# Spreading the head norms' factors over the channels: high and low parts in one operand, one product of 64 rows instead of two of 128

## The chip, the core and the metric

The kernel runs on one core of one Trainium2 chip. The metric is the device time of one execution in microseconds (us), less is better. The core has TensorE (matmuls; PE in the profile, its weight loads PEld), VectorE (DVE), ScalarE (ACT), GpSimd (POOL) and SyncE (SP, which issues the DMAs). Each works through its own list of instructions in order; the engines meet at semaphores.

## The reference, cut to what matters

Three transformer layers on 512 tokens of 1024 channels: a first block (feed-forward, mixed sliding-window attention and gated linear attention, feed-forward, gated embedding) and two layers of a second block (differential attention, then attention over selected keys, each followed by an MLP). What the change touches is the norm over the channels of one head, which is taken of queries, keys and outputs:

```python
def rms_norm(x, g=None):
    xf = x.astype(jnp.float32)
    y = xf * lax.rsqrt(jnp.mean(xf * xf, axis=-1, keepdims=True) + NORM_EPS)
    if g is not None:
        y = y * g.astype(jnp.float32)
    return y.astype(x.dtype)
...
    q = apply_partial_rope(rms_norm(q.reshape(B, S, 2 * H, d), q_g), cos, sin) * (d ** -0.5)
    k = apply_partial_rope(rms_norm(k.reshape(B, S, 2 * H, d), k_g), cos, sin)
```

Here d is 64: the 128 channels of one tile are two heads, and each head and token has one factor, the reciprocal root of the mean square.

## The kernel before

Activations lie with channels on the 128 partitions and the 512 tokens along the row, so a tile is 128x512. Weights come in blocks of 256 columns (`load`, on SP). fp32 accuracy is got from the faster type fp32r by splitting each operand in two: ScalarE rounds a block to its high part (`hi`, line 254), VectorE subtracts to get the low part (`lo`, line 262), and each product is made of three matmuls (`mm3`: high by high, high by low, low by high), all through the helper `mm`, line 596. A block of 256 output columns over 1024 input channels (`blk`) is 48 such matmuls of 128x512; `tok_blk` makes tokens the output rows and has matmuls of 128x256.

The order on each engine is written out by hand. TensorE's small steps of the norms are put between the matmuls of the blocks by `after` and `mid` callbacks, which run after an input tile k or a token tile t.

The norms of heads run in eight groups, listed in the table `GN`: "gq" (5 tiles, queries and key of the first block), "gla" (4), "dq" (8), "dk" (8), "sub" (8), "cq" (2), "kx" (1) and "sk" (8): 44 tiles. Each group goes so:

- `gn_stat` (TensorE): the squares times a 0/1 matrix `sel` of 32 columns give the mean square of each head and token, in four column groups of the array, in bank 4.
- ScalarE takes the root into `rs_sq`: heads on 16 partitions of each group of 32, one group of 32 for each 128 tokens.
- `gn_rsqrt` (VectorE): the reciprocal (line 1832); four copies of 16x128 (line 1834) lay the factors out as 16 rows by 512 tokens in `rs_wide`, which is half of `buf_d`; a cast of all 128 partitions gives the high part `rs_hi` (line 1836), a subtraction the low part `rs_lo` (line 1729). `rs_clear` (line 1828) zeroes `rs_wide` beforehand, since only 16 of its rows are written.
- `gn_step` (TensorE), once for each tile: `spread`, a 0/1 matrix of 128x128 with one column for each channel, is the stationary operand, and two matmuls, with `rs_hi` and `rs_lo` as the moving operands, copy each head's factor to the head's 64 channels in PSUM.
- `gn_scale` (VectorE): the tile is multiplied by the spread factors and the gain.

The spreading products are placed so: "gq" one behind each token tile of the blocks of `gv`; "gla" two in a row, then one and one inside the output projection; "dq" one behind input tiles 2 to 5 of two blocks; "dk" one behind each token tile of two blocks; "sub" three in a row ahead of the output projection and one behind each of its first five input tiles; "cq" behind input tiles 6 and 7 of a narrow block; "kx" one inside a block; "sk" four times two in a row inside the value blocks. In the second layer of the second block the dots of the index heads (`dots`, fp32 products of 64 rows, queries and keys of one head) stand in the blocks in the same way, as do the rotations (`rope_turn`, `rotate`: one fp32 product of 128x128 by 512).

`rs_hi` lies where `ssq` lies, the sum of squares of the big norms, which TensorE reads in `stats`.

Of the kernel before, what the change touches and what calls it, by code (L numbers as in the profile page):

```python
# [14 lines left out]
F32 = mybir.dt.float32  # L15
# [4 lines left out]
ALU = mybir.AluOpType  # L20
# [34 lines left out]
def constants():  # L55
# [11 lines left out]
    spread[np.arange(KT * P) // HD, np.arange(KT * P)] = 1  # L67
# [53 lines left out]
def program(nc, io, out):  # L121
# [3 lines left out]
    with ctx:  # L125
# [44 lines left out]
        rs_lo = nc.alloc_sbuf_tensor_at("rs_lo", [P, S], F32R, offset=buf_d_at)  # L170
        rs_wide = buf_d[:, 1, :]
# [422 lines left out]
        def _(pe):  # L594
# [105 lines left out]
            def gn_step(name, i, rope=False):  # L700

                idx = GN[name]["tiles"][i][2]
                if i == 0:
                    pe.wait_ge(*use(name, "_rs", 1))
                if (name, i) == ("sk", 0):
                    pe.wait_ge(sem("dot_relu"), 24)
                before = use(name, "_nrm", i - 1)
                if before[1] > 0:
                    pe.wait_ge(*before)
                dst = spread_bank(i)  # L710
                mm(dst, spread[:, idx * P:(idx + 1) * P], rs_hi[:], True, False)
                mm(dst, spread[:, idx * P:(idx + 1) * P], rs_lo[:], False, True).then_inc(use(name, "_bc")[0], 1)
                if rope and i >= 1:
                    rotate(i - 1)
# [1004 lines left out]
        def _(dve):  # L1719
# [107 lines left out]
            def rs_clear():  # L1827
                link(dve.memset(rs_wide, 0.0))

            def gn_rsqrt(name):  # L1830
                dve.wait_ge(*use(name, "_rms", 1))
                link(dve.reciprocal(rs_sq[:], rs_sq[:]))
                for n in range(NT):
                    last = dve.tensor_copy(rs_wide[0:16, n * P:(n + 1) * P], rs_sq[32 * n:32 * n + 16, :])
                link(last)
                link(dve.tensor_copy(rs_hi[:], rs_wide))
                tt(rs_lo[:], rs_wide, rs_hi[:].bitcast(F32), ALU.subtract).then_inc(use(name, "_rs")[0], 1)
# [114 lines left out]
            rs_clear()  # L1952
# [24 lines left out]
            stt(buf_c[:], buf_a[:], -1.0, buf_a[:], ALU.mult, ALU.max).then_inc(sem("gate_abs"), 1)  # L1977
            gn_rsqrt("gq")
# [140 lines left out]
            rs_clear()  # L2119
            rs_clear()  # L2120
# [39 lines left out]
            c = at["diff"]  # L2160
            rs_clear()
            stats(4)
# [95 lines left out]
            c = at["dsa"]  # L2258
            rs_clear()
            stats(6)  # L2260
# [264 lines left out]
```

## Time and profile before

| | |
|---|---|
| median of 3 runs | 2367.93 us (2367.92 to 2369.07) |
| the profiled execution | 2366.88 us |
| its span, first to last instruction | 2364.9 us |
| TensorE matmuls busy | 2282.6 us (97%), 11712 of them |
| TensorE weight loads busy | 1848.5 us (78%) |
| VectorE busy | 1241.8 us (53%) |
| ScalarE busy | 777.5 us (33%) |
| GpSimd busy | 154.7 us (7%) |
| mean granted TensorE clock | 0.989 of full speed |

A matmul's duration reaches from its start to its modelled end; matmuls follow each other before the one ahead has ended, so the distance from start to start tells what one costs in a full stream. An fp32 product is recorded as two instructions, an fp32r product as one; both are written f32 in the rows. In a timeline, a square bracket has the idle time of the engine before an instruction and who ended it. A shape 64*128 is the part of the array in use, rows by columns.

### The profile page before, as it was taken

To read this page: it belongs to the slowest core of one execution; us is meant where nothing else is said; L and a number is where in the kernel's file an instruction comes from. 1 tells how busy PE (TensorE), PEld (TensorE's weight loads), DVE (VectorE), ACT (ScalarE), POOL (GpSimd) and SP (SyncE) were. 2 spreads that over 40 slices of the span, in tenths; PEclk is the share of its full clock that TensorE was granted. 3 is DMA by queue.
4 is the path that set the end of the run, shared out by engine and by line. 5 is a ranking of instruction groups with operands and counts; after the bars stand their busy time and mean duration, and the time that the engine had idled before them with its cause. 6 is when DMAs were issued, how large, how long until landed. Compare 5 with 4: busy or idle time off the path is not lost.

```text
span 2364.9 us, 28586 instructions
## 1 busy us (share of the span) xinstructions
PE 2282.6 (97%) x11712; PEld 1848.5 (78%) x11712; DVE 1241.8 (53%) x1470; ACT 777.5 (33%) x1009; POOL 154.7 (7%) x109
## 2 busy tenths in 40 slices
PE   6999999989999999999998999999999989999998
PEld 5888888867788887887875788888876858888887
DVE  5434346577544345475557553444557763544443
ACT  3222234335322323353227321222334574222221
POOL 2000001030100100030000100000100301000000
PEclk9999999999999999999989999999999999999999
DMA  4332322220232322233330123232232201323221
GB/s 145 100 96 89 107 80 90 91 75 19 69 101 97 99 89 89 84 101 101 90 90 1 54 92 97 95 107 89 76 110 77 67 19 54 106 90 100 96 89 71
DMA packets 192321, 200.55 MB, mean 85 GB/s; under 512 B 6178, under 2 KB 187520, under 8 KB 192226
## 3 DMA queue, kind: packets, MB, share of 16 engines
q1 hardware_dynamic: 192226, 199.22, 26.7%
q8 instruction: 68, 1.11, 0.2%
q14 instruction: 27, 0.22, 0.0%
HBM read 191.93 MB, written 2.10 MB: 82 GB/s over the span
## 4 chain that ended last, share of the span: by engine, by line
PE 87%; DVE 8%; ACT 2%; issue 1%; SPq 0%; DMA 0%; POOL 0%; DVEq 0%; ACTq 0%
PE psum L596 86%; DVE w_lo L262 1%; DVE sm L2191 1%; ACT w_hi L254 1%; ACT free_h L1284 1%; DVE h_lo L1732 1%; DVE arena L1729 0%; PE psum L1050 0%; DVE free_x L1729 0%; DVE free_h L1732 0%; ACT arena L1284 0%; DVE buf_a L1729 0%; DVE sm L2040 0%; DMA arena<-arena 0%; DVE free_x L2296 0%
## 5 line engine op out<-in xcount | busy, mean ns | idle before, releaser
L596 PE MATMUL psum<-xg_lo,w_hi 128*128 128x512 f32 x1568 | 609.4, 391 | 2.8 <-DVE xg_lo L1729 1.6
L596 PE MATMUL psum<-xg_hi,w_hi 128*128 128x512 f32 x1520 | 597.0, 393 | 3.0 <-DVE w_lo L262 2.6
L596 PE MATMUL psum<-xg_hi,w_lo 128*128 128x512 f32 x1520 | 593.7, 391 | 0.0
L254 ACT ACTIVATE w_hi<-w_raw 128x2048 fp32r<-128x2048 f32 (+1 forms) x183 | 348.1, 1902 | 488.9 <-PE psum L596 488.9
L262 DVE TENSOR_TENSOR w_lo<-w_raw,w_hi 128x2048 fp32r<-128x2048 f32 (+1 forms) x179 | 410.0, 2291 | 163.8 <-ACT w_hi L254 163.4
L596 PE MATMUL psum<-h_hi,w_hi 128*128 128x512 f32 x1144 | 451.9, 395 | 4.4 <-DVE w_lo L262 2.5
L596 PE MATMUL psum<-h_hi,w_lo 128*128 128x512 f32 x1144 | 445.7, 390 | 0.0
L596 PE MATMUL psum<-h_lo,w_hi 128*128 128x512 f32 x1144 | 445.6, 390 | 0.0
L596 PEld LDWEIGHTS psum<-xg_lo,w_hi 128*128 128x128 f32 x1568 | 295.4, 189 | 66.3 <-issue 3.2
L596 PEld LDWEIGHTS psum<-xg_hi,w_hi 128*128 128x128 f32 x1520 | 286.9, 189 | 67.8 <-issue 6.1
L596 PEld LDWEIGHTS psum<-xg_hi,w_lo 128*128 128x128 f32 x1520 | 286.7, 189 | 60.2
L596 PEld LDWEIGHTS psum<-h_hi,w_hi 128*128 128x128 f32 x1144 | 214.7, 188 | 61.9 <-issue 11.5
L596 PEld LDWEIGHTS psum<-h_hi,w_lo 128*128 128x128 f32 x1144 | 214.7, 188 | 45.2
L596 PEld LDWEIGHTS psum<-h_lo,w_hi 128*128 128x128 f32 x1144 | 214.8, 188 | 44.8 <-issue 1.4
L1732 DVE SCALAR_TENSOR_TENSOR x_res<-psum,x_res 128x512 f32<-128x512 f32 x136 | 87.7, 686 | 306.9 <-PE psum L596 306.9
L1729 DVE TENSOR_TENSOR buf_b<-psum,rstd 128x512 f32<-128x512 f32 x108 | 69.6, 686 | 195.2 <-PE psum L596 195.2
L1284 ACT ACTIVATE xg_hi<-buf_d 128x1024 f32 (+1 forms) x32 | 34.0, 1062 | 265.7 <-DVE buf_d L1732 265.7
L1284 ACT ACTIVATE h_hi<-buf_d 128x1024 f32 (+1 forms) x22 | 23.3, 1061 | 198.7 <-DVE buf_d L1729 198.7
L2435 POOL TENSOR_TENSOR ssq<-ssq,sq 128x512 f32<-128x512 f32 x48 | 75.3, 1569 | 150.3 <-ACT sq L1284 146.2
L2432 POOL TENSOR_TENSOR ssq<-sq 128x512 f32<-128x512 f32 x8 | 11.0, 1370 | 1121.0 <-ACT sq L1284 1121.0
L596 PE MATMUL psum<-w_hi,h_hi 128*128 128x256 f32 x256 | 76.1, 297 | 0.0
L596 PE MATMUL psum<-w_lo,h_hi 128*128 128x256 f32 x256 | 72.7, 284 | 0.0
(293 smaller groups left out, 2143.9 us busy)
## 6 DMA issues: line engine op xcount, KB each, us to landing
w_raw<-in_mlp_w SPq DMA_DIRECT2D x64, 1024.0 KB, 5.3
w_raw<-in_ffn_w_gate SPq DMA_DIRECT2D x22, 1024.0 KB, 5.3
w_raw<-in_ffn_w_up SPq DMA_DIRECT2D x22, 1024.0 KB, 5.3
w_raw<-in_ffn_w_down SPq DMA_DIRECT2D x16, 1024.0 KB, 5.1
w_raw<-in_diff_w_in SPq DMA_DIRECT2D x12, 1024.0 KB, 5.1
w_raw<-in_w_in SPq DMA_DIRECT2D x9, 1024.0 KB, 5.1
w_raw<-in_dsa_w_in SPq DMA_DIRECT2D x9, 1024.0 KB, 5.3
w_raw<-in_ffn_w_down SPq DMA_DIRECT2D x8, 768.0 KB, 4.5
```

The source lines that it names most:

```text
L254: e.activation(w_hi[:, c % 2, 0:n], w_raw[:, c % 2, 0:n], ACT.Copy).then_inc(sem("hi_done"), 1)
L262: e.tensor_tensor(w_lo[:, c % 2, 0:n], w_raw[:, c % 2, 0:n], w_hi[:, c % 2, 0:n].bitcast(F32), ALU.subtract).then_inc(sem("lo_done"), 1)
L596: return pe.matmul(out, lhsT, rhs, start=start, stop=stop)
L1284: return act.activation(out_, in_, f, **kw)
L1729: return dve.tensor_tensor(o, x, y, op)
L1732: return dve.scalar_tensor_tensor(out=o, in0=x, scalar=s_, in1=y, op0=op0, op1=op1)
L2191: ins = dve.tensor_reduce(sm[:, so:so + 2], psum[:, b:b + 2, 0:w], AX.X, ALU.max, negate=True)
L2432: ins = pool.tensor_tensor(dst, sq[:, 0, :], sq[:, 1, :], ALU.add)
L2435: ins = pool.tensor_tensor(dst, dst, sq[:, t % 2, :], ALU.add)
```

## The change

`spread` gets its 16 rows of ones a second time, from row 32 on. `rs_hi` now holds the high parts in rows 0 to 15 and the low parts in rows 32 to 47, with zeros between, and one matmul of 64 rows (0 to 63) adds the two while it spreads them. `gn_rsqrt` splits first, on `rs_sq` (128 columns), into the two halves of `rs_part`, and lays out both with 8 copies. `rs_clear` zeroes 64 rows of `rs_hi` instead of 128 rows of `rs_wide`, and is called three times instead of five: in "mix" directly ahead of the factors of "gq", in "diff" and "dsa" behind `stats`, since `rs_hi` shares its place with `ssq`; the two calls ahead of "gla" are gone.

```diff
--- before.py
+++ after.py
@@ -64,7 +64,9 @@
     sel[:, 2, 14:16] = 1 / 256
     c["c_sel"] = sel.reshape(P, -1)
     spread = np.zeros((P, KT * P), np.float32)
-    spread[np.arange(KT * P) // HD, np.arange(KT * P)] = 1
+
+    for r0 in (0, 32):
+        spread[r0 + np.arange(KT * P) // HD, np.arange(KT * P)] = 1
     c["c_spread"] = spread
     rot = np.zeros((P, P), np.float32)
     for h0 in (0, HD):
@@ -167,8 +169,7 @@
         ssq = alias("ssq", [P, S], F32, 4 * KB + S * 4)
         sq = alias("sq", [P, 2, S], F32, 4 * KB + 2 * S * 4)
         rs_hi = alias("rs_hi", [P, S], F32R, 4 * KB + S * 4)
-        rs_lo = nc.alloc_sbuf_tensor_at("rs_lo", [P, S], F32R, offset=buf_d_at)
-        rs_wide = buf_d[:, 1, :]
+        rs_part = nc.alloc_sbuf_tensor_at("rs_part", [P, 2, P], F32R, offset=buf_d_at)
         rs_sq = sb("rs_sq", [P, P])
         cos_t = sb("cos_t", [P, S])
         sin_t = sb("sin_t", [P, S])
@@ -708,8 +709,7 @@
                 if before[1] > 0:
                     pe.wait_ge(*before)
                 dst = spread_bank(i)
-                mm(dst, spread[:, idx * P:(idx + 1) * P], rs_hi[:], True, False)
-                mm(dst, spread[:, idx * P:(idx + 1) * P], rs_lo[:], False, True).then_inc(use(name, "_bc")[0], 1)
+                mm(dst, spread[0:64, idx * P:(idx + 1) * P], rs_hi[0:64, :]).then_inc(use(name, "_bc")[0], 1)
                 if rope and i >= 1:
                     rotate(i - 1)
 
@@ -1825,16 +1825,18 @@
                         between(g)
 
             def rs_clear():
-                link(dve.memset(rs_wide, 0.0))
+                link(dve.memset(rs_hi[0:64, :].bitcast(F32), 0.0))
 
             def gn_rsqrt(name):
                 dve.wait_ge(*use(name, "_rms", 1))
                 link(dve.reciprocal(rs_sq[:], rs_sq[:]))
+                link(dve.tensor_copy(rs_part[:, 0, :], rs_sq[:]))
+                link(tt(rs_part[:, 1, :], rs_sq[:], rs_part[:, 0, :].bitcast(F32), ALU.subtract))
                 for n in range(NT):
-                    last = dve.tensor_copy(rs_wide[0:16, n * P:(n + 1) * P], rs_sq[32 * n:32 * n + 16, :])
-                link(last)
-                link(dve.tensor_copy(rs_hi[:], rs_wide))
-                tt(rs_lo[:], rs_wide, rs_hi[:].bitcast(F32), ALU.subtract).then_inc(use(name, "_rs")[0], 1)
+                    for part in range(2):
+                        last = dve.tensor_copy(rs_hi[32 * part:32 * part + 16, n * P:(n + 1) * P],
+                                               rs_part[32 * n:32 * n + 16, part, :])
+                last.then_inc(use(name, "_rs")[0], 1)
 
             def gn_scale(name, i):
                 z, o, idx, g = GN[name]["tiles"][i]
@@ -1949,7 +1951,6 @@
 
 
             c = at["mix"]
-            rs_clear()
             stats(1)
             for i in range(2):
                 evac_scaled(c + i, aq[:, 2 * i:2 * i + 2, :])
@@ -1975,6 +1976,7 @@
             dve.wait_ge(sem("gate_read"), 1)
             ts(buf_b[:], buf_a[:], 0.0, None, ALU.min)
             stt(buf_c[:], buf_a[:], -1.0, buf_a[:], ALU.mult, ALU.max).then_inc(sem("gate_abs"), 1)
+            rs_clear()
             gn_rsqrt("gq")
             dve.wait_ge(sem("gate_ln"), 1)
             link(tt(buf_b[:], buf_b[:], buf_c[:], ALU.subtract))
@@ -2116,8 +2118,6 @@
                 if h % 2:
                     dve.wait_ge(*use("gla", "_sq", h // 2 + 1))
                 stt(gla_o[:, h, :], bank[4 + h], gains[:, G_GLA:G_GLA + 1], gog[:, h, :], ALU.mult, ALU.mult).then_inc(sem("gla_oc"), 1)
-            rs_clear()
-            rs_clear()
             gn_split("gla", h_hi, h_lo)
             for i in range(4):
                 residual(at["wout1"], i, 1.0, 2)
@@ -2158,8 +2158,8 @@
 
 
             c = at["diff"]
+            stats(4)
             rs_clear()
-            stats(4)
             for i in range(4):
                 evac_scaled(c + i, q2[:, 2 * i:2 * i + 2, :])
                 lo(dve, c + 2 + i)
@@ -2256,8 +2256,8 @@
 
 
             c = at["dsa"]
+            stats(6)
             rs_clear()
-            stats(6)
 
             def halves(n, v):
                 return v.rearrange("p (a k) -> p a k", a=2) if n == 3 else v
```

On TensorE, inside the second block of "dq", from one spreading product to the next, before:

```order
L596 MATMUL psum<-rs_hi,spread 128x512
L596 MATMUL psum<-rs_lo,spread 128x512
L596 MATMUL psum<-h_hi,w_hi 128x512
L596 MATMUL psum<-h_lo,w_hi 128x512
L596 MATMUL psum<-h_hi,w_lo 128x512
L596 MATMUL psum<-h_hi,w_hi 128x512
L596 MATMUL psum<-h_lo,w_hi 128x512
L596 MATMUL psum<-h_hi,w_lo 128x512
```

and now:

```order
L597 MATMUL psum<-rs_hi,spread 128x512
L597 MATMUL psum<-h_hi,w_hi 128x512
L597 MATMUL psum<-h_lo,w_hi 128x512
L597 MATMUL psum<-h_hi,w_lo 128x512
L597 MATMUL psum<-h_hi,w_hi 128x512
L597 MATMUL psum<-h_lo,w_hi 128x512
L597 MATMUL psum<-h_hi,w_lo 128x512
```

One of the two spreading products is gone; the weight products (h_hi, h_lo are the activations there) stand as before. In the built program the product that stays uses a tile of 64 rows by 128 columns of the array; those around it use 128 by 128.

On VectorE, the factors of "gq", between the gate's absolute value (buf_c) and the gate's difference (buf_b), before:

```order
L1732 SCALAR_TENSOR_TENSOR buf_c<-buf_a 128x1024
L1832 RECIPROCAL rs_sq<-rs_sq 128x128
L1834 COPY buf_d<-rs_sq 16x128 x4
L1836 CAST rs_hi<-buf_d 128x512
L1729 TENSOR_TENSOR rs_lo<-buf_d,rs_hi 128x512
L1729 TENSOR_TENSOR buf_b<-buf_b,buf_c 128x1024
```

and now:

```order
L1732 SCALAR_TENSOR_TENSOR buf_c<-buf_a 128x1024
L1828 MEMSET rs_hi 64x512
L1832 RECIPROCAL rs_sq<-rs_sq 128x128
L1833 CAST rs_part<-rs_sq 128x128
L1729 TENSOR_TENSOR rs_part<-rs_sq,rs_part 128x128
L1837 COPY rs_hi<-rs_part 16x128 x8
L1729 TENSOR_TENSOR buf_b<-buf_b,buf_c 128x1024
```

The clear has moved here from ahead of the norm's reciprocals; split and layout have changed places, and four copies have become eight.

## Rows read from the trace of the kernel before

**Rows 1.** Which lines hold the chain that ended last (the page, part 4)

```profile
PE psum L596 86%; DVE w_lo L262 1%; DVE sm L2191 1%; ACT w_hi L254 1%; ACT free_h L1284 1%; DVE h_lo L1732 1%; DVE arena L1729 0%; PE psum L1050 0%; DVE free_x L1729 0%; DVE free_h L1732 0%; ACT arena L1284 0%; DVE buf_a L1729 0%; DVE sm L2040 0%; DMA arena<-arena 0%; DVE free_x L2296 0%
```

**Rows 2.** The chain in order of time: start us, us, what, number of instructions

```profile
482.81 0.70 DVE buf_b L1729
...
1109.67 107.34 PE psum L596 x702
...
1814.12 26.31 PE psum L596 x208
```

**Rows 3.** Timeline of TensorE in "dq": start us, us, engine, line, operation, out<-in, shapes

```profile
1143.01 0.40 PE L596 MATMUL psum<-h_hi,w_lo 128*128 128x512 f32 x1
1143.24 0.39 PE L596 MATMUL psum<-rs_hi,spread 128*128 128x512 f32 x1
1143.47 0.39 PE L596 MATMUL psum<-rs_lo,spread 128*128 128x512 f32 x1
1143.71 0.39 PE L596 MATMUL psum<-h_hi,w_hi 128*128 128x512 f32 x1
1143.93 0.39 PE L596 MATMUL psum<-h_lo,w_hi 128*128 128x512 f32 x1
```

**Rows 4.** Groups of instructions: count | busy us, mean ns | idle before

```profile
L596 PE MATMUL psum<-rs_hi,spread 128*128 128x512 f32 x44 | 18.8, 428 | 5.7 <-DVE rs_lo L1729 5.7
```

**Rows 5.** Timeline around two dots of 64 rows, matmuls and weight loads (PEld)

```profile
1782.57 0.40 PE L596 MATMUL psum<-h_hi,w_lo 128*128 128x512 f32 x1
...
1782.89 1.13 PE L596 MATMUL psum<-arena 64*128 64x512 f32 x4
...
1783.95 0.19 PEld L596 LDWEIGHTS psum<-h_hi,w_hi 128*128 128x128 f32 x1 [0.76 <-issue]
1783.95 0.50 PE L596 MATMUL psum<-h_hi,w_hi 128*128 128x512 f32 x1
...
1784.29 0.39 PE L596 MATMUL psum<-h_lo,w_hi 128*128 128x512 f32 x1
```

**Rows 6.** Timeline of TensorE around one fp32 rotation of 128 rows

```profile
1162.92 0.40 PE L596 MATMUL psum<-h_hi,w_lo 128*128 128x512 f32 x1
1163.15 1.02 PE L596 MATMUL psum<-buf_a,rot 128*128 128x512 f32 x2
...
1164.25 0.40 PE L596 MATMUL psum<-h_lo,w_hi 128*128 128x512 f32 x1
```

**Rows 7.** Groups of VectorE, the nearest in size to the new steps among them

```profile
L1834 DVE COPY buf_d<-rs_sq 16x128 f32<-16x128 f32 x32 | 6.9, 216 | 0.6
...
L1729 DVE TENSOR_TENSOR rs_lo<-buf_d,rs_hi 128x512 fp32r<-128x512 f32 x8 | 5.5, 692 | 0.3
...
L1836 DVE CAST rs_hi<-buf_d 128x512 fp32r<-128x512 f32 x8 | 3.4, 428 | 0.3
...
L1828 DVE MEMSET buf_d<- 128x512 f32 x5 | 2.4, 485 | 0.4 <-ACT rs_sq L1284 0.2
...
L1729 DVE TENSOR_TENSOR free_x<-free_x,mask_bf 128x128 f32<-128x128 f32 x3 | 0.9, 292 | 0.1
...
L1938 DVE CAST ident_bf<-ident 128x128 bf16<-128x128 f32 x1 | 0.2, 217 | 0.0
```

**Rows 8.** Timelines of TensorE where it waits for factors: "sub", "cq", "sk"

```profile
1305.27 0.50 PE L596 MATMUL psum<-rs_hi,spread 128*128 128x512 f32 x1 [3.60 <-DVE rs_lo L1729]
...
1734.78 0.50 PE L596 MATMUL psum<-rs_hi,spread 128*128 128x512 f32 x1 [0.26 <-DVE rs_lo L1729]
...
1814.12 0.63 PE L596 MATMUL psum<-rs_hi,spread 128*128 128x512 f32 x1 [1.82 <-DVE rs_lo L1729]
1814.54 0.63 PE L596 MATMUL psum<-rs_lo,spread 128*128 128x512 f32 x1
```

**Rows 9.** Timelines of VectorE behind the factors of "gq" and in "dsa"

```profile
464.90 1.23 DVE L1729 TENSOR_TENSOR buf_b<-buf_b,buf_c 128x1024 f32<-128x1024 f32 x1 [0.60 <-ACT buf_c L1284]
...
1730.45 0.69 DVE L1729 TENSOR_TENSOR arena<-psum,rstd 128x512 f32<-128x512 f32 x1 [3.80 <-PE psum L596]
```

## The prediction

> **What bounds the kernel now.** I read the chain that ended last first: 86% of the span stands on TensorE's matmuls of line 596 [rows 1], so a matmul taken out or a gap put in counts almost everywhere. Then the chain in order of time, to see in which stretches this holds at the eight places with spreading products [rows 2]: TensorE carries it through the query norms of the first layer up to 482.8 us, where VectorE takes over; through all of "dq" and "dk" (107 us in one piece); and through the "sk" products. The same is so at "gla", "sub" and "kx". Of the 44 tiles one product (the fifth of "gq", after 482.8) lies off the chain. Last the timelines, for the distance from start to start, since durations of matmuls overlap: one 128x512 product takes 0.39 us, but the next starts 0.23 us after it [rows 3].
>
> **What the change removes on TensorE.** Each of the 44 tiles had two products, the first of them in [rows 4]. The second starts 0.23 after the first and the next weight product 0.24 after it [rows 3]: the second costs 0.235 us where TensorE is full, 44 x 0.235 = 10.3 us if nothing came in its place.
>
> **What it adds on TensorE.** The one product that stays has 64 rows of weights instead of 128, and stands between products of 128 rows. The trace has this step for another product: the dots of the index heads, 64*128, inside the same stream of 128-row products. There the next group starts 0.32 after the last 128-row product instead of 0.23, and on the way back the first 128-row product takes 0.50 instead of 0.39 and the one behind it starts 0.34 later [rows 5]. From 1782.57 to 1784.29 are 1.72 us. In them are two plain distances (0.46) and one fp32 product in each half of the array, side by side. What an fp32 product of 512 columns takes without a change of shape is seen at the rotation: 1162.92 to 1164.25 are 1.33, less 0.46 is 0.87 [rows 6]. So going to 64 rows and back costs 1.72 - 0.46 - 0.87 = 0.39 us. The weight load is no longer under the product before it, on either side.
>
> The Trainium skill, TensorEngine Tiling (Array Packing), section Key Properties, says that changing the tiling mode, unlike changing the tile, drains TensorE. The rows of the dots agree with it, at 0.39 us for both ways; the built change has such a mode change wherever its product has 128-row neighbours. Without such a drain, and with the product's time unchanged, the sum would be that of the first rival below.
>
> **How often.** A lone product pays 0.39 and saves 0.235: +0.155. On the chain these are 4 of "gq", 2 of "gla", 8 of "dq", 8 of "dk", 5 of "sub", 1 of "kx": 28. Two products in a row pay once and save twice: 0.39 - 0.47 = -0.08; these are 1 pair of "gla" and 3 of "sk". 28 x 0.155 - 4 x 0.08 = 4.34 - 0.32 = **+4.0 us**. The remaining 7 tiles (3 of "sub", 2 of "cq", 2 of "sk") stand behind waits, and 1 is off the chain; 28 + 8 + 7 + 1 = 44.
>
> Ends for the price of the round trip: below, only the shifts of the starts, 0.09 on the way in and 0.11 on the way out, 0.20 in all, if the exposed loads cost nothing; above, the whole previous product and a whole load shown on each side, 2 x (0.40 - 0.23 + 0.19) = 0.72 (a weight load takes 0.19, [rows 5]). I take 0.39, since the dots have the same tile shape and the same neighbours; what differs is that they are fp32 and two at a time.
>
> **The factors on VectorE.** Before, after the reciprocal: 4 copies of 0.216, a cast of 0.428, a subtraction of 0.692: 1.98 us. After: a cast of 128 columns (nearest: 0.217), a subtraction of 128 columns (0.292), 8 copies of 0.216: 2.24 us [rows 7]. With one more link and the distance of copies, which is some 0.01 over their length, **+0.3 us** until the factors are ready. This counts where TensorE waits for them, at three places [rows 8]:
> - "sub": +0.3. The second tile's factors now wait for two products instead of four, at least -0.47, of which VectorE's scaling of the first tile, which stands before the second's, takes a part back: -0.4. Net -0.1.
> - "cq": +0.3, two products less (-0.47), one way out and one in (0.2 + 0.2): +0.2.
> - "sk", at the lower of the two clock levels (starts 0.43 apart): +0.3, two products less (-0.85), the way out at that clock (0.2 to 0.4): -0.2.
>
> Together -0.1, with ends -1.0 (the waits turn out hidden) and +0.9 (they pass in full and nothing is given back).
>
> **The clears.** Five memsets of 0.485 [rows 7] become three. The two ahead of "gla" go from VectorE before its factors; but TensorE did not wait for those factors, so nothing is gained. In "diff" and "dsa" the clear moves behind the reciprocals of the norm: it now delays the scaled copies and the low part of the weights by 0.5, and behind these VectorE idles 3.80, waiting for TensorE's next block (in "dsa" [rows 9]; "diff" is built alike): hidden; uncovered it would be 0.5 each. In "gq" the clear and the longer factors add 0.8 to VectorE at 461; 0.60 of this is its wait for ScalarE [rows 9], the rest falls in later waits for TensorE, since the chain stays on TensorE up to 482.8. Queued behind are the scan, the scaled gk and a low part that no TensorE wait needs so early. No wait is added; SP, POOL and ScalarE do the same as before.
>
> **Sum.** +4.0 - 0.1 = +3.9 us. The profiled execution took 2366.88 (span 2364.9), so 2370.8 by its own time; it was 1.05 under the median of the three runs, 2367.93. Against the median: **2371.8 us**, +0.16%. What the measurement can tell from no change is about 0.2%, 4.7 us: 2363.2 to 2372.7. With x for the round trip the whole sum is 32x - 8.6, so it crosses that line at x = 0.42.
>
> **Rivals.**
> 1. The product of 64 rows costs no more than any other: the fp32r form or the half array at position 0 flows without a gap. Then 42 products on the chain are saved (28, the 8 of the pairs, 6 of the 7 behind waits), -9.9, and the three waits give +0.9: -9.0, **2358.9**. For it: nothing in the trace shows an fp32r product of 64 rows. Against it: every row of a 64-row group among 128-row ones shows the gap, and the tile shape is all that sets that group's edges apart from the rotation's. The Trainium skill, TensorE: Matmul & The Clock Gate, section Why this matters for your kernels, says that a single product of few contraction rows takes as long as one of 128; alone, that would give this rival's time, and the drain is what speaks against it here. Chance 0.10.
> 2. Half the price, because a single one-pass product hides one way: x = 0.20, sum -2.2, **2365.7**. For it: each way is an effect by itself, about 0.2 each. With it goes the case that VectorE's or ScalarE's waits absorb the added time. Chance 0.15.
> 3. Slower: the round trip is dearer for this product than for the dots. These keep the array for four instructions, so part of the next load may be under them; one product of 0.21 us covers less. The place is the 28 lone products; it decides from x = 0.42. At x = 0.50 the sum is +7.4, **2375.3**; at the upper end 0.72 it is +14.4. For it: the row of the dots is near that line, only 0.03 below. Against it: a shape change can hardly cost more than what lies open behind the dots, where the last of the group has no successor of its shape either. Chance 0.27.
>
> **How the numbers follow.** Forecast (x from 0.34 to 0.42) 0.48, by itself 2369.5 to 2373; rivals 0.10, 0.15, 0.27. The range from 2364.5 to 2376.5 holds the forecast, the second rival and most (0.20) of the third: 0.83. Faster by over 0.2%: 0.10 of the first rival and 0.02 of the second: 0.12. Slower: 0.27 and 0.05 of the forecast's upper edge: 0.32. Within: 0.56.
>
> **What the next profile would show.** The product of rs_hi named 64*128, 44 times, a duration near 0.50 instead of 0.39, a start 0.32 after its 128-row neighbour, 0.50 for the first product behind it and a start 0.34 later. From 1143.01's place to the second product behind the spread some 1.08 us instead of 0.92. Factors ready 0.3 us later after the reciprocal, and the waits for them ended by a copy into rs_hi. The forecast is wrong if that distance is 0.70 (rival 1) or over 1.1 (rival 3), or if TensorE's extra time meets a wait that grows less by as much.

## The result and the profile after

The changed kernel takes **2373.44 us** (median of 20 runs, 2370.43 to 2376.87), the one before on the same chip 2366.88 (20 runs, 2365.64 to 2369.07). The ratio is 1.0027, with a 95% interval from 1.0021 to 1.0033: 6.4 us slower (6.6 between the medians), just over the 0.2% that a measurement can tell from no change. Its profiled execution took 2371.83 us, with a span of 2369.9 against 2364.9.

From the page of the changed kernel, parts 1 and 4 (engines' busy time; lines of the chain that ended last):

```profile
PE 2285.1 (96%) x11661; PEld 1839.8 (78%) x11668; DVE 1242.8 (52%) x1500; ACT 777.1 (33%) x1009; POOL 154.1 (7%) x109
...
PE psum L597 87%; DVE w_lo L263 1%; DVE sm L2191 1%; ACT w_hi L255 1%; ACT free_h L1284 1%; PE psum L1050 1%; DVE h_lo L1732 0%; DVE free_x L1729 0%; DVE free_h L1732 0%; DVE arena L1729 0%; ACT arena L1284 0%; DVE buf_a L1729 0%; DVE sm L2042 0%; DMA arena<-arena 0%; DMA w_raw<-in_ffn_w_gate 0%
```

The bound has not moved: TensorE's matmuls, now line 597 (one line lower), hold 87% of the chain as against 86% [rows 1].

Timeline of TensorE in "dq", the place that answers to [rows 3] (start us, us, engine, line, operation, out<-in, shapes):

```profile
1143.90 0.39 PE L597 MATMUL psum<-h_hi,w_lo 128*128 128x512 f32 x1
1144.21 0.50 PE L597 MATMUL psum<-rs_hi,spread 64*128 64x512 f32 x1
1144.64 0.50 PE L597 MATMUL psum<-h_hi,w_hi 128*128 128x512 f32 x1
1144.98 0.39 PE L597 MATMUL psum<-h_lo,w_hi 128*128 128x512 f32 x1
```

The product of 64 rows starts 0.31 after its neighbour, the product behind it 0.43 later and the next one 0.34 later: 1.08 us from 1143.90 to 1144.98, where the two products of [rows 3] needed 0.92. That is the picture of the dots [rows 5]. All 16 places of "dq" and "dk" and 11 of the 14 lone ones elsewhere that stand behind no wait cost 0.15 to 0.16 more. Of the other three, one of "gq" cost 0.09 and one of "gla" 0.04, where the product behind had started late before as well, and one of "sub" lay at the lower clock in both kernels.

Groups of the changed kernel, of TensorE and VectorE, that answer to [rows 4] and [rows 7] (busy us, mean ns | idle before):

```profile
L597 PE MATMUL psum<-rs_hi,spread 64*128 64x512 f32 x44 | 21.3, 507 | 7.1 <-DVE rs_hi L1837 6.7 <-DVE buf_a L1732 0.4
L1837 DVE CAST rs_hi<-rs_part 16x128 fp32r<-16x128 f32 x64 | 13.9, 217 | 1.0
L1729 DVE TENSOR_TENSOR rs_part<-rs_sq,rs_part 128x128 fp32r<-128x128 f32 x8 | 2.3, 292 | 0.3
L1833 DVE CAST rs_part<-rs_sq 128x128 fp32r<-128x128 f32 x8 | 1.8, 228 | 0.3
L1828 DVE MEMSET rs_hi<- 64x512 f32 x3 | 1.5, 485 | 0.4 <-DVE rstd_tok L1749 0.3
```

Four copies became eight of the same length, the cast and the subtraction fell to 0.228 and 0.292. The clears are three of 0.485. The wait of TensorE for the factors went from 5.7 us [rows 4] to 6.7, at the same three places. On TensorE's timeline, beside [rows 8]:

```profile
1308.40 1.12 PE L597 MATMUL psum<-rs_hi,spread 64*128 64x512 f32 x2 [3.92 <-DVE rs_hi L1837]
...
1738.52 0.50 PE L597 MATMUL psum<-rs_hi,spread 64*128 64x512 f32 x1 [0.59 <-DVE rs_hi L1837]
...
1818.25 0.73 PE L597 MATMUL psum<-rs_hi,spread 64*128 64x512 f32 x2 [2.17 <-DVE rs_hi L1837]
```

They are 0.32, 0.33 and 0.35 longer than before.

So the places of the lone products are as they were forecast, and with the rest of its sum they account for about 3.9 us. The question for the experiments is where the rest comes from. A suspect is in the trace already: TensorE's granted clock falls from its upper level (2.4 GHz, 1.00) to the lower (1.2 GHz, 0.50) for short stretches, and not in the same ones in both kernels. Stretches of the changed kernel and then of the one before (us from and to, length, busy us and instructions of each engine, PEclk, DMA share, GB/s):

```profile
1919.00:1926.00 7.00, 5.43 (x48) 3.42 (x48) 4.79 (x10) 6.43 (x17) 0.00 (x0) 1.00 0.00 0
1926.30:1933.10 6.80, 5.26 (x23) 3.12 (x24) 2.53 (x5) 1.24 (x2) 0.00 (x0) 0.50 0.00 0
```

```profile
1814.40:1817.80 3.40, 3.40 (x14) 3.00 (x14) 3.19 (x11) 0.00 (x0) 0.00 (x0) 0.51 0.14 36
...
1875.00:1935.00 60.00, 50.22 (x457) 33.15 (x458) 42.59 (x86) 41.16 (x102) 4.98 (x4) 1.00 0.11 36
```

The changed kernel runs 6.8 us at the lower level from 1926.3, after 7 us in which TensorE was busy for 5.43. The kernel before has its stretch at 1814.4, and none from 1875 to 1935. I aligned the two traces product by product: at 1725 us (of the kernel before) the changed one is 3.43 behind, after the same total of time at the lower level; at 1940 it is 5.0 behind, and after that nothing changes to the end. The stretch at 1814, which only the kernel before has, brings the two some 1.6 together, and the one at 1926 puts 2.7 between them; the rest up to 5.0 is places and waits.

### The profile page after: what moved, and what is told of

It is laid out like the page before. It is cut to its first block, busy times and chain, and to the rows that moved or that the text cites. A ratio compares the mean times of both kernels' runs of the same rounds, so it can differ in the third digit from the quotient of the medians.

```text
span 2369.9 us, 28518 instructions
## 1 busy us (share of the span) xinstructions
PE 2285.1 (96%) x11661; PEld 1839.8 (78%) x11668; DVE 1242.8 (52%) x1500; ACT 777.1 (33%) x1009; POOL 154.1 (7%) x109
## 4 chain that ended last, share of the span: by engine, by line
PE 88%; DVE 8%; ACT 2%; issue 1%; SPq 0%; DMA 0%; POOL 0%; DVEq 0%; ACTq 0%
PE psum L597 87%; DVE w_lo L263 1%; DVE sm L2191 1%; ACT w_hi L255 1%; ACT free_h L1284 1%; PE psum L1050 1%; DVE h_lo L1732 0%; DVE free_x L1729 0%; DVE free_h L1732 0%; DVE arena L1729 0%; ACT arena L1284 0%; DVE buf_a L1729 0%; DVE sm L2042 0%; DMA arena<-arena 0%; DMA w_raw<-in_ffn_w_gate 0%
## 5 line engine op out<-in xcount | busy, mean ns | idle before, releaser
L255 ACT ACTIVATE w_hi<-w_raw 128x2048 fp32r<-128x2048 f32 (+1 forms) x183 | 348.2, 1903 | 491.3 <-PE psum L597 491.3
```

The source lines that it names most:

```text
L255: e.activation(w_hi[:, c % 2, 0:n], w_raw[:, c % 2, 0:n], ACT.Copy).then_inc(sem("hi_done"), 1)
```

## The experiments

They came in three groups. The first takes the change apart, the second asks what added time costs, and the third looks at the clock's stretches in further executions. In the first group the kernel before took 2367.64 (27 runs), in the second 2367.57 (33 runs).

### One product of 128 rows

```diff
-                mm(dst, spread[0:64, idx * P:(idx + 1) * P], rs_hi[0:64, :]).then_inc(use(name, "_bc")[0], 1)
+                mm(dst, spread[:, idx * P:(idx + 1) * P], rs_hi[:]).then_inc(use(name, "_bc")[0], 1)
...
-                link(dve.memset(rs_hi[0:64, :].bitcast(F32), 0.0))
+                link(dve.memset(rs_hi[:].bitcast(F32), 0.0))
```

> The changed kernel with its one product over all 128 rows: rows 64 to 127 of both operands are zeros, rs_clear zeroes 128 rows. Theory (the change of tile shape costs 0.39 us for the way to 64 rows and back): no change of shape is left, a spreading product starts 0.23 after its neighbour and the next one 0.235 after it; 42 products on the chain are saved, -9.9, and the longer factors give back at most 0.9: 9 us below the kernel before, about 0.996 of it. Rival (the slowdown comes from VectorE: eight copies, the moved clears): the product's rows do not matter, the time stays that of the changed kernel, 6 us above the kernel before.

> The changed kernel with its spreading product and its clears at 128 rows again, for an interval beside the other three. Its places are 9 us shorter than before's by the sum, and it measured 4.7 less. Theory A (clock stretches fall by where the work lies): again 4 to 5.5 us under before, at a mean clock under before's. Theory B (changes of shape make them; here there are none): 9 us under, the first measurement being off.

Measured: 2362.93 (11 runs), ratio 0.9984 (0.9975 to 0.9993); again 2361.78 (11 runs), ratio 0.9978 (0.9969 to 0.9987). So by these ratios 3.8 and 5.2 us faster than the kernel before, not 9. TensorE in "dq", one place of a third profile of this kernel:

```profile
1142.90 0.40 PE L597 MATMUL psum<-h_hi,w_lo 128*128 128x512 f32 x1
1143.14 0.39 PE L597 MATMUL psum<-rs_hi,spread 128*128 128x512 f32 x1
1143.37 0.39 PE L597 MATMUL psum<-h_hi,w_hi 128*128 128x512 f32 x1
1143.60 0.39 PE L597 MATMUL psum<-h_lo,w_hi 128*128 128x512 f32 x1
```

0.70 us instead of 0.92: the full 0.23 is saved, and against the changed kernel 0.38. The shape of the product alone, same columns, same operands otherwise, makes the difference between a saving and a loss at this place. The price of the place was right here too; the total was not, and that is the second half of this study.

### Both products of the kernel before at 64 rows

Only the lower half of the rows is multiplied; all of the factors lie in it.

```diff
-                mm(dst, spread[:, idx * P:(idx + 1) * P], rs_hi[:], True, False)
-                mm(dst, spread[:, idx * P:(idx + 1) * P], rs_lo[:], False, True).then_inc(use(name, "_bc")[0], 1)
+                mm(dst, spread[0:64, idx * P:(idx + 1) * P], rs_hi[0:64, :], True, False)
+                mm(dst, spread[0:64, idx * P:(idx + 1) * P], rs_lo[0:64, :], False, True).then_inc(use(name, "_bc")[0], 1)
```

> The kernel before, with both spreading products cut to rows 0 to 63 (rows 16 to 63 are zeros there); all else is as before. Theory: 37 trips to 64 rows and back at 0.39, of which 32 are paid in full on the chain: +12.5 us, and up to 1 more behind the three waits; 2379 to 2381 where the kernel before has 2367, ratio 1.005 to 1.006. From the product before the pair to the second one after it 1.31 us instead of 0.93. Rival (a product of 64 rows costs what one of 128 does, VectorE is to blame): no difference from the kernel before.

Measured: 2385.43 (5 runs, 2378.97 to 2385.8), ratio 1.0064 (1.005 to 1.0078), 15.1 us by the ratio. TensorE in "dq":

```profile
1149.62 0.39 PE L596 MATMUL psum<-h_hi,w_lo 128*128 128x512 f32 x1
1149.94 0.50 PE L596 MATMUL psum<-rs_hi,spread 64*128 64x512 f32 x1
1150.28 0.40 PE L596 MATMUL psum<-rs_lo,spread 64*128 64x512 f32 x1
1150.61 0.50 PE L596 MATMUL psum<-h_hi,w_hi 128*128 128x512 f32 x1
1150.94 0.39 PE L596 MATMUL psum<-h_lo,w_hi 128*128 128x512 f32 x1
```

1149.62 to 1150.94 are 1.32, where the same two products at 128 rows take 0.925: 0.395 for the round trip alone, with nothing else changed. That settles the price. It does not settle the total: two of the five runs took 2379, some 11.5 us over the kernel before, and three, the profiled one among them, 2385.4 to 2385.8, some 18 over. The sum of 12.5 to 13.5 lies between the two groups, and no trace of a run of the lower group is there.

### The products of "dq" and "dk" two in a row

```diff
-                if 2 <= k < 6:
+                if k in (3, 5):
+                    gn_step("dq", k - 3)
                     gn_step("dq", k - 2)
...
-                if 2 <= k < 6:
+                if k in (3, 5):
+                    gn_step("dq", 1 + k)
                     gn_step("dq", 2 + k)
...
-            tok_blk(c + 9, after=lambda t: gn_step("dk", t), a=xg(4))
+            tok_blk(c + 9, after=lambda t: [gn_step("dk", t - 1), gn_step("dk", t)] if t % 2 else None, a=xg(4))
...
```

The block behind it (tiles 4 to 7 of "dk") is changed in the same way.

> The changed kernel with the 16 lone products of dq and dk issued two in a row (dq behind input tiles 3 and 5, dk behind every second token tile): 8 trips to 64 rows instead of 16, the number of products is the same. Theory (the price is per trip): 8 x 0.39 = 3.1 us less than the changed kernel, some 3 us above the kernel before. Rival (the price is per product, since each load of 64 rows lies open): the same as the changed kernel, 6 us above the kernel before.

Measured: 2371.17 (11 runs), ratio 1.0015 (1.0006 to 1.0024), 3.5 us over the kernel before; for the changed kernel that number is 5.0 to 6.4, so the pairs give back 1.5 to 2.9 of the 3.1 that 8 round trips are worth. TensorE at the first pair of "dq":

```profile
1129.61 0.39 PE L597 MATMUL psum<-h_hi,w_lo 128*128 128x512 f32 x1
1129.92 0.73 PE L597 MATMUL psum<-rs_hi,spread 64*128 64x512 f32 x2
1130.59 0.50 PE L597 MATMUL psum<-h_hi,w_hi 128*128 128x512 f32 x1
1130.93 0.39 PE L597 MATMUL psum<-h_lo,w_hi 128*128 128x512 f32 x1
```

1.32 us for two tiles. The round trip is paid once for a run of products, as the forecast's pairs had it (-0.07 against the four products of before).

### VectorE's part alone

The changed kernel with the new factors, but the full product issued twice, so that TensorE has before's work; the first result is overwritten.

```diff
-                mm(dst, spread[0:64, idx * P:(idx + 1) * P], rs_hi[0:64, :]).then_inc(use(name, "_bc")[0], 1)
+                mm(dst, spread[:, idx * P:(idx + 1) * P], rs_hi[:])
+                mm(dst, spread[:, idx * P:(idx + 1) * P], rs_hi[:]).then_inc(use(name, "_bc")[0], 1)
...
-                link(dve.memset(rs_hi[0:64, :].bitcast(F32), 0.0))
+                link(dve.memset(rs_hi[:].bitcast(F32), 0.0))
```

> VectorE's part of the change alone: factors split first and laid out by eight copies, clears moved as in the changed kernel (but over 128 rows), and the product of 128 rows issued twice for each tile, the second writing the same values again, so that TensorE has as many products as before. Theory: only the three waits for factors grow, 0.3 us each: +0.5 to +1.0 us, no change that can be measured. Rival (VectorE is to blame for the slowdown): +5 to +6 us.

Measured: 2368.20 (11 runs), ratio 1.0003 (0.9994 to 1.0012). The factors, the copies and the moved clears are worth nothing that can be measured; the interval reaches from -1.4 to +2.8 us.

### The same time without a change of shape

The changed kernel with a product of 128 rows, and one or two more ahead of it where it is alone or the first of a pair (none at the first three of "sub"), with columns chosen so that the place is as long as that of the changed kernel.

```diff
-                mm(dst, spread[0:64, idx * P:(idx + 1) * P], rs_hi[0:64, :]).then_inc(use(name, "_bc")[0], 1)
+                w = spread[:, idx * P:(idx + 1) * P]
+                follows = {"gla": (1,), "sub": (0, 1, 2), "sk": (1, 3, 5, 7)}.get(name, ())
+                for cols in () if i in follows else (448,) if (name, i) in (("cq", 0), ("sk", 0)) else (512, 336):
+                    mm(dst[:, 0:cols], w, rs_hi[:, 0:cols])
+                mm(dst, w, rs_hi[:]).then_inc(use(name, "_bc")[0], 1)
...
-                link(dve.memset(rs_hi[0:64, :].bitcast(F32), 0.0))
+                link(dve.memset(rs_hi[:].bitcast(F32), 0.0))
```

> The change with a spreading product of 128 rows again, and ahead of it one to two products more of 128 rows (512 and 336 columns; 448 at the first of cq and of sk), none inside a run of spreading products; their results are overwritten. They are chosen so that each lone place takes the 1.08 us that it takes in the changed kernel, with no change of shape. Question: why the changed kernel is 6.6 us behind the one before, where its places of lone products account for about 3.9. Theory A, the time put into TensorE's row alone moves the work against the stretches at the lower clock, and more or longer ones fall on it: as the changed kernel on the same chip, 5.5 to 7 us over before. Theory B, the idle 0.1 us at each change of shape is what brings more stretches at the lower clock: without it the places alone count, 3 to 4.5 us over before, and a mean clock as before's (0.9895 over its runs).

Measured: 2373.49 (11 runs), ratio 1.0022 (1.0013 to 1.0031), 5.2 to 5.9 us by ratio and by medians, not less than the changed kernel beside it (4.5 to 5.0, below). Its profile has a stretch of 6.8 us at the lower clock from 1925.8, as the changed kernel has from 1926.3. **Theory B falls**: the gaps of the shape change do not bring anything that the same time filled with work would not bring.

### 3.9 us in one piece

```diff
+                        if p == 0:
+                            for _ in range(17):
+                                mm(bank[7], xg_hi[:, 0, 0:P], xg_hi[:, 0, :])
```

> The kernel before, with 17 more products of 128 rows and 512 columns in a row at one place in the first feed-forward stage, into a bank whose content is overwritten; nothing else. At 0.23 us each that is 3.9 us put into TensorE's row in one piece, with everything behind it later by as much. Theory A (where work lies against the stretches at the lower clock decides what is added beyond the sum): a difference from before that misses 3.9 by 1.5 us or more, to either side. Theory B (only changes of shape bring more of them): 3.5 to 4.3 us over before.

Measured: 2370.65 (11 runs), ratio 1.0013 (1.0004 to 1.0022), 3.1 us. Its profile has 3.9 at the place and nothing more behind: from there to the end every section is as long as before (the table below). The difference is 0.8 under the sum, so theory A's "1.5 or more to either side" missed. This shift of everything behind it brought no further stretches at the lower clock, so where the time is put matters. One amount was tried; whether another would bring some is not shown.

### The changed kernel again

> The changed kernel once more, on the same chip as the others of this call. Both theories: 5.8 to 7 us over before, as measured. What its runs add is the spread of its mean clock and whether time and mean clock go together from run to run: theory A and B both say that a run with a clock lower by 0.001 is about 2.4 us longer.

Measured: 2372.04 (11 runs), ratio 1.0021 (1.0012 to 1.003), 4.5 to 5.0 us, under the 5.8 to 7 that both theories expected. The expectation that 0.001 of mean clock is 2.4 us was wrong: of its runs those at 0.988 reach from 2370.47 to 2373.96, and one at 0.990 took 2371.77. The mean over the whole span also counts stretches in which TensorE idles, where the level costs nothing.

### Further executions of three kernels

No edit; one more profiled execution each, two of the kernel before.

> The kernel before, in one more profiled execution. Question: do the stretches at the lower clock stand at the same places in each execution of one kernel? If they belong to the program alone: the same as in its first profile (from about 295, 511, 531, 941, 1220, 1306 and 1814 us) and a span within 0.5 us of 2364.9. If they also depend on the execution: at least one of the short ones is gone or elsewhere, and the span is off by about 1.6 us for each.

> The kernel before, a third profiled execution, with the same two answers: the same places and a span within 0.5 us of 2364.9, or one short stretch or more at another place and 1.6 us for each.

> The kernel with the products of dq and dk two in a row, which measured 3.5 us over the one before although its profiled execution had ended 1.1 us ahead of it, with 6.8 us less of it at the lower clock. If stretches at the lower clock are what its other runs had more of: a span of 2367 to 2369.5 here, with a stretch near 1926 us or near 1814 us that the first profile of it lacked. If not: the same stretches as in its first profile, whatever the span is.

> The changed kernel with products of 128 rows, a third profiled execution; the first two had the stretches near 1735, 1875 and 1920 us that the kernel before lacks. If they belong to the shorter places: they are here again, the span 2360 to 2363.5. If they belong to the execution: at least one of the three is gone, and 1.6 us with it.

To read them I use marks on TensorE: the product of `ssq` with `mean` in the norm in front of "dq" (**A**), the first product with `sel` among the rows in front of "sub" (**B**), and the product of `ssq` with `mean` behind the second layer (**C**). Their rows in the first profile of the kernel before, in the changed kernel, and in the third profile of the kernel with one product of 128 rows (start us, us, ...):

```profile
1076.96 1.02 PE L596 MATMUL psum<-ssq,mean 128*128 128x512 f32 x2
1298.60 0.65 PE L596 MATMUL psum<-buf_a,sel 128*32 128x128 f32 x16
2015.28 1.02 PE L596 MATMUL psum<-ssq,mean 128*128 128x512 f32 x2
```

```profile
1077.20 1.02 PE L597 MATMUL psum<-ssq,mean 128*128 128x512 f32 x2
1301.42 0.64 PE L597 MATMUL psum<-buf_a,sel 128*32 128x128 f32 x16
2020.29 1.02 PE L597 MATMUL psum<-ssq,mean 128*128 128x512 f32 x2
```

```profile
1076.18 1.02 PE L597 MATMUL psum<-ssq,mean 128*128 128x512 f32 x2
1293.39 0.64 PE L597 MATMUL psum<-buf_a,sel 128*32 128x128 f32 x16
2012.44 1.02 PE L597 MATMUL psum<-ssq,mean 128*128 128x512 f32 x2
```

The distances of these marks in all profiled executions, in us; behind C every one of them takes 349.6:

| kernel | start to A | A to B | B to C |
|---|---|---|---|
| before, three executions | 1076.96, 1078.25, 1077.22 | 221.64, 220.73, 220.70 | 716.68, 716.65, 716.66 |
| changed, two | 1077.20, 1077.11 | 224.22, 224.09 | 718.87, 718.12 |
| one product of 128 rows, three | 1076.49, 1077.42, 1076.18 | 217.19, 217.20, 217.21 | 719.03, 719.11, 719.05 |
| the same time, no change of shape | 1075.71 | 224.27 | 719.85 |
| in pairs, two | 1075.76, 1078.56 | 219.53, 219.01 | 718.93, 721.92 |
| 3.9 us in one piece | 1081.34 | 220.69 | 716.72 |
| both products at 64 rows | 1081.90 | 228.31 | 723.65 |
| VectorE's part alone | 1076.58 | 220.82 | 716.38 |

Between **A and B** the places rule: 16 lone ones. The kernel with one product of 128 rows should be 16 x 0.235 = 3.8 shorter and is 3.5 to 4.5 shorter; the changed one should be 2.5 longer and is 2.5 to 3.5 longer.

Between **B and C** the kernel with one product of 128 rows does less work on TensorE than the kernel before, in 19 tiles, and yet takes **2.4 us more, in all three executions to 0.1 us**. What it does there, from its third profile, and the same stretch in the second profile of the kernel before (columns as for the stretches above):

```profile
1727.00:1734.20 7.20, 4.66 (x20) 3.25 (x19) 6.49 (x16) 3.26 (x4) 0.00 (x0) 1.00 0.41 127
1734.20:1737.70 3.50, 3.50 (x17) 2.25 (x15) 2.13 (x1) 1.06 (x3) 0.00 (x0) 0.51 0.11 38
...
1867.00:1874.00 7.00, 5.25 (x47) 4.53 (x47) 6.48 (x15) 2.66 (x8) 0.00 (x0) 1.00 0.47 150
1874.20:1877.60 3.40, 3.40 (x22) 2.03 (x16) 1.24 (x4) 1.22 (x5) 0.00 (x0) 0.50 0.00 0
1894.70:1898.10 3.40, 3.10 (x26) 2.80 (x28) 3.26 (x9) 3.33 (x6) 0.04 (x1) 0.50 0.02 5
1911.00:1918.00 7.00, 5.56 (x50) 3.54 (x48) 4.92 (x10) 6.43 (x17) 0.00 (x0) 1.00 0.00 0
1918.60:1925.40 6.80, 5.77 (x26) 3.17 (x26) 2.38 (x5) 1.41 (x3) 0.00 (x0) 0.50 0.00 0
```

```profile
1740.00:1744.00 4.00, 4.00 (x25) 2.91 (x24) 2.29 (x1) 2.03 (x4) 0.00 (x0) 1.00 0.19 61
1814.70:1818.10 3.40, 3.40 (x14) 3.02 (x14) 3.19 (x11) 0.00 (x0) 0.00 (x0) 0.51 0.16 41
1875.00:1935.00 60.00, 50.20 (x455) 33.14 (x453) 42.58 (x87) 40.89 (x101) 4.98 (x4) 1.00 0.11 36
```

The kernel before has one stretch at the lower level between 1725 us and C, from 1814 on, in all three executions. The one with less work has four in this execution, 17.0 us in all; in another the one from 1895 is absent and the other three are there. Aligned with the kernel before, it falls back by 1.7 us in the stretch at 1734, 1.7 at 1874, 0.1 at 1895 and 2.7 at 1919, and gains 1.6 by not having the one at 1814: 4.6 us given back. Of the 4.5 that the 19 places would save by 0.235 each, 2.1 arrives. 716.66 - 2.1 + 4.6 = 719.2; the marks say 719.05. So of the expected 9 us two parts are missing. One is waits for VectorE that grow as TensorE's own work shrinks: 0.3 us at each of the three waits for factors, 0.4 behind a product of "gq", at "sub" 0.4 behind the second product and 0.4 more ahead of the output projection. The other is the lower clock. Its three profiled executions took 2364.41, 2365.34 and 2364.05 us, where its medians are 2362.93 and 2361.78, so in its typical execution probably less than 4.6 is given back.

What my expectations got: the kernel with one product of 128 rows has its stretches near 1735, 1875 and 1920 us here again, with a span of 2362.0, as expected if they belong to the kernel. The places of the short stretches do differ from execution to execution (in the kernel before, one at 295 us in two of the three, at 615 instead in the third), and these cost the same 1.6 us at either place, so its spans agree within 1.0 (2364.9, 2365.2, 2364.2). But a part belongs to the kernel: the stretches behind 1725 us. The second execution in pairs had a span of 2369.1 against 2363.8 in its first, within what I expected (2367 to 2369.5), but not by stretches at 1926 or 1814: both executions have one near 1814 and one near 1880. What the second had more of is a longer one at 1303 us (10.2 us instead of 6.8, 1.6 us in the aligned traces) and the one below, which cost 1.8. They make 3.4 of the 5.3 between the spans; by the table 2.8 more stand ahead of A, and 0.5 is gained between A and B.

```profile
1740.20:1743.60 3.40, 3.40 (x10) 2.61 (x9) 2.31 (x2) 1.61 (x3) 0.00 (x0) 0.50 0.30 103
```

The kernel with one product of 128 rows beats both others and is the version to keep: some 0.2% (0.16 and 0.22) under the kernel before, and 0.4% under the changed one measured beside it (2361.78 against 2372.04).

## Why the prediction was right or wrong

**What bounds the kernel: right.** TensorE before and after, and added time on it shows.

**The price of the round trip: right, 0.39.** Measured 0.395 by the two products at 64 rows, +0.155 at a lone place, -0.06 to -0.07 for a pair where -0.08 was forecast. The dots were the right row to go by, although they are fp32 and side by side. The Trainium skill, TensorEngine Tiling (Array Packing), section Key Properties, has the drain at a change of mode. The runs agree, and give it the size in this stream: in the rows of "dq" the starts come 0.08, 0.20 and 0.11 us later than at full shape, 0.39 for both ways.

**Rival 1** (no price) is out by the same rows, and so is the second (half price). The rule that a single product of few rows takes as long as one of 128 (the Trainium skill, TensorE: Matmul & The Clock Gate, section Why this matters for your kernels) does not help between neighbours of another shape: the product itself may be no longer, but 1.08 us stand where the kernel with the 128-row product has 0.70. **Rival 3** got its result, a time over the line, without its mechanism: x was 0.39, not 0.50.

**How often: mostly right.** The four lone products of "gq" stand on TensorE as forecast, and the changed kernel is 0.74 further behind at 505 us than at 460 (with the fifth, which was taken to lie off the chain, and 0.09 instead of 0.155 at one). But 20 us later 0.5 of it is gone. TensorE waits there for a transfer, up to 510.7 us in the kernel before, and the wait got shorter. The row of before, between 440 and 625 us, and of the changed kernel (waited for: us, times, longest):

```profile
PE psum L596 <- DMA arena<-arena: 3.4, 1, 3.4
```

```profile
PE psum L597 <- DMA arena<-arena: 2.9, 1, 2.9
```

The forecast had counted all 0.62 of it, having read the chain only up to where it leaves TensorE at 482.8. That term was 0.5 too high; in the second execution of the changed kernel the wait is 2.6, and nothing of the term is left. The prediction had named extra time that meets a wait as a sign of being wrong; here that happened at one of its places.

**The factors: the delay right, what follows the waits in part.** From the end of the reciprocal to the last write 0.33 more, and at the three waits 0.32 to 0.35 more. But at "sub" the products less gave back only 0.18 of the 0.4 counted, since TensorE then waits 0.42 us for buf_a, and 0.69 instead of 0.32 for the next operand of VectorE: its first three tiles cost +0.14 where -0.1 was forecast. The two of "cq" stand apart, so they make two trips and not the one that was counted: +0.46 where +0.2 was. At "sk" the two profiles lie at different clocks there and can't be compared. In all the factors are worth nothing (ratio 1.0003 with VectorE's part alone). The clears are hidden as forecast.

**The sum: wrong, by a missing term.** The forecast was +3.9; measured were +6.6 between the medians of the first comparison, +4.5 of the second, +4.6 between the mean spans of the profiled executions (2369.4 against 2364.8). "+4.0 - 0.1" holds only what happens at the places, and takes for granted that all other work takes the time that it took before. It doesn't: between B and C the changed kernel lost 2.2 and 1.5 us in its two executions, where the sum has 0.6 for the places, some 1.1 with the terms of "sub" and "cq" as measured. In the first, the stretch at the lower clock near 1926 costs 2.7 and the absence of the one at 1814 gives back 1.6. In the second, a stretch near 1306 is longer (10.2 us instead of 6.8), the one at 1814 is absent too, and one of 3.4 us near 1903 is new. Both executions are 1.0 to 1.6 us faster than the medians of their runs, so what a typical run loses beyond them stands in no trace. +3.9 lies within 0.2% of the kernel before, which had the higher chance (0.56), and the measured ratio just beyond it, which had 0.32. The range held the time because it reached up for rival 3, which is luck as to the reason.

**What is shown and what isn't.** Shown: the price of the round trip, by changes of the product's rows alone; that the same time without a change of shape does not cost less; that a kernel with shorter places takes 2.4 us more than the kernel before between B and C, in three executions out of three, with 13.6 to 17.0 us at the lower clock behind 1725 us where the kernel before has 3.4; and that a lump of 3.9 us elsewhere brought no such loss. That the lower clock is the whole of what the sum misses is not shown: it is read from aligned traces of single executions. Nor is it shown what in the attention part decides where its stretches fall. Ahead of three of them TensorE waited often (busy for 4.66 of 7.2 us and for 5.25 and 5.56 of 7 in the rows above), but so it does in the kernel before at the last two, where the clock stays up (busy for 50.20 of 60 us from 1875). I know no edit that would take the clock's fall away without changing the work, and none was tried.

## What to carry to other kernels

A product of fewer rows among products of 128 isn't free: price the round trip (here 0.39 us) against the product that it saves (0.235), and count the runs, not the products, since a run pays once; with zeros in the other rows the full shape saved about what the half shape lost. In this kernel, bound by TensorE, the sum of places was good to the hundredth for most lone places, but missed the whole by 0.6 to 2.7 us for the changed kernel and by 3 to 5 for the one with a product of 128 rows. So look at the granted clock of the stretches in which TensorE waits often, in both kernels and more than one execution, before a remainder is put down to the change. And when a term is put on the chain, look one wait further than the place where it stands: a transfer or another engine may take it back.

## What the runs showed of the hardware

- Going from 128 rows to 64 and back costs TensorE 0.395 us in a stream of 512-column products (1.32 against 0.925), once for a run of them, and as much in one of 256-column products (+0.155 net at both). The fp32 dots had shown 0.39, so the price is the same in fp32 and fp32r here.
- Less work on TensorE can take longer: 719.05 us against 716.66 between the same two marks in profiled executions, with 17.0 and 3.4 us at the lower clock behind 1725 us. Each 3.4 us at 1.2 GHz in a full stretch cost 1.6 to 1.8 us.
- The mean granted clock of a run does not give its time: in the first comparison the changed kernel's runs at 0.989 took 2373.44 to 2374.93, and four at 0.988 only 2370.43 to 2370.64.
